# Decayed queries of a gated delta rule: scaled before their transposes, or after them by a matrix of exponentials

## The chip, the cores and the metric

The kernel runs on one core of one Trainium2 chip. The metric is the device time of one execution, in microseconds; three runs of the kernel before took 1568.45, 1568.95 and 1569.41 us, median 1568.95. Everything is float32 or the fp32r form of it.

## The reference, cut to what matters

A trunk of two layers over 256 tokens of width 1024. Layer 0 is sliding-window attention and a dense SwiGLU; layer 1 is a gated DeltaNet and a SwiGLU of 8 experts. The change is in the DeltaNet, in the decayed queries `q_dec` of the chunked delta rule (16 value heads of 128, 8 heads of q and k, each used by two value heads; chunks of 64 tokens):

```python
def chunk_gated_delta_rule(q, k, v, beta, g):
    ...
    gc = jnp.cumsum(g.reshape(bsz, nc, CHUNK, nh).transpose(0, 3, 1, 2), axis=-1)
    decay = jnp.exp(jnp.where(causal, gc[..., :, None] - gc[..., None, :], -jnp.inf))
    k_beta = k * beta[..., None]
    a_low = jnp.where(strict, jnp.einsum('bhnid,bhnjd->bhnij', k_beta, k) * decay, 0.0)
    t_inv = lax.linalg.triangular_solve(eye + a_low, ...)
    u = t_inv @ (v * beta[..., None])
    w = t_inv @ (k_beta * jnp.exp(gc)[..., None])
    attn_intra = jnp.einsum('bhnid,bhnjd->bhnij', q, k) * decay
    q_dec = q * jnp.exp(gc)[..., None]
    k_tail = k * jnp.exp(g_last[..., None] - gc)[..., None]

    def step(state, inp):
        q_n, u_n, w_n, a_n, kt_n, gl_n = inp
        v_new = u_n - w_n @ state
        o_n = q_n @ state + a_n @ v_new
        ...
```

The kernel takes chunks of 128 tokens instead of 64, so there are two blocks of tokens, and the state is passed on once. `q_dec` enters only in `q_n @ state`, so it is used in the second block alone, though it is made for both.

## The kernel before, in words

Each engine has its own program, written out by hand in the order in which it runs; engines meet in semaphores, and an engine that waits holds up all that stands behind it in its own program. Nothing reorders the work.

**The delta rule** runs in four groups of four value heads (`for g in range(GROUPS)`). A tile of "eight" is 128 x (8 x 128): two blocks of tokens (b) by four heads. In a group, in order: conv and SiLU of q, k, v in the layout with channels on partitions; transposes back, to tokens on partitions (`back_psum`); norms of q and k; `qk`, the normed q and k (2 heads of each in each block). Then TensorE makes

- R (L1831): ones times `gm`, so that every partition of banks 0 and 1 holds the row of gate sums; VectorE subtracts the column from it (L1179), takes the smaller of it and its negative (L1181), and ScalarE's Exp (L831) makes the decays `E`;
- eight transposes of `qk` (L1843) into banks 0 and 1, copied by ScalarE to `qkT` (L835);
- the products k by k and k by q (L1851) into banks 2 and 3;
- eight transposes of `qdec` (L1857) into banks 4 and 5, copied by ScalarE to `qdecT` (L840);
- transposes of T (L1864) into banks 0 and 1, one set for each block.

GpSimd multiplies `E` by beta to `EB` (L563), scales q by exp of the gate sum to `qdec` (helper `scaled`, L550), and masks `E` with the triangle (L568). VectorE multiplies the products by `EB` to `A` (L1211), cuts `T`, the first level of the inverse, from it (L1217), and multiplies the others by the masked `E` to `attnT` (L1221). Then come six levels that double the inverse (L1880, L1889, L1899), `new_values` (L1908, L1910), state and outputs (L1937, and L1939 with `qdecT`).

**Filling.** Between these steps TensorE works off other matmuls in units of four steps: the projections of this and the next group, and the output projections of the group before. `filling(n)` goes up to a count in the table `FILLED`. Each is a triple (L1470 to L1472): the weights are split in two fp32r parts, `whi` (a cast on ScalarE, L638) and `wlo` (the rest, a subtraction on VectorE, L959), by panels of 128 x 2048 in three slots. `ahead(n)` on ScalarE and VectorE says up to which panel each has split at that place of its program. The additions of output projections to X (L1143) stand on VectorE between two such splits, in groups 2 to 4, and later fillings wait for them.

The steps of the prediction touch the following waits and places: TensorE's waits at L1843, L1851, L1857 and L1864; ScalarE's stretch from L831 to the `ahead(2)` behind L840; GpSimd's stretch from L563 to L568; VectorE's `projected_v(g + 1)`, which writes `prj_v`, a tile in the same place of memory as `qdec`.

## Time and profile before

| what | value |
|---|---|
| median of three runs | 1568.95 us (1568.45 to 1569.41) |
| span of the profiled execution | 1563.7 us; the page gives no other time of it |
| TensorE (PE) busy | 1521.7 us, 97% of the span |
| VectorE (DVE) busy | 558.4 us, 36% |
| ScalarE (ACT) busy | 379.3 us, 24% |
| GpSimd (POOL) busy | 184.3 us, 12% |
| delta-rule groups | from about 325 to 650 us of the span |

The times of single instructions are from that one execution, and count from the start of its span. A busy time overlaps with that of the next instruction on TensorE, since matmuls are pipelined; the time that an instruction takes of TensorE is read from one start to the next. In a row of a timeline the first number is the start, the second how long the instruction (or the xN of them) took; what stands in brackets is how long its engine sat idle before it, and which instruction ended that.

### The profile page before, as it was taken

The page shows a single profiled execution, that of the slowest core. Times are in us where ns is not written, and L with a number is a line of the kernel's source. Part 1 is how long each engine was busy: PE and PEld are TensorE (multiplying, and loading weights), DVE is VectorE, ACT ScalarE, POOL GpSimd, SP SyncE. Part 2 cuts the span into 40 slices and gives each one's busy share as a digit, 9 for nine tenths or more (in the row PEclk, how much of TensorE's full clock was granted, in tenths as well). Part 3 has the DMA queues.
Part 4 walks back from the last instruction along what each step waited for, and adds up shares of the span by engine and source line. Part 5 has one row for each costly group of instructions (what it writes and reads, how often), then busy time and mean ns, then how long its engine had stood idle before and what let it go on. Part 6 is the DMA issues. An engine that isn't in the chain of part 4 may idle for free.

```text
span 1563.7 us, 34934 instructions
## 1 busy us (share of the span) xinstructions
PE 1521.7 (97%) x15639; PEld 1043.7 (67%) x15639; DVE 558.4 (36%) x803; ACT 379.3 (24%) x604; POOL 184.3 (12%) x182
## 2 busy tenths in 40 slices
PE   9999999999999998999999999999999999999997
PEld 7778888777777787733756765666657557556544
DVE  5754455585857666421212121121212112121113
ACT  5554344564645463210000000000000000000000
POOL 0100000134433325100000000000000000000100
PEclk9999999999999999999999999999999999999999
DMA  9237555542232300699999999999999999999991
GB/s 350 95 129 229 189 186 188 188 154 90 82 109 76 114 1 2 276 415 408 409 410 408 405 409 407 406 411 405 406 408 411 404 407 411 405 408 408 412 410 80
DMA packets 145354, 450.38 MB, mean 288 GB/s; under 512 B 10624, under 2 KB 41888, under 8 KB 130880
## 3 DMA queue, kind: packets, MB, share of 16 engines
q1 hardware_dynamic: 141680, 437.10, 72.5%
q0 software_dynamic: 3536, 11.14, 1.8%
q8 instruction: 123, 2.02, 0.5%
q14 instruction: 15, 0.12, 0.0%
HBM read 440.87 MB, written 7.34 MB: 287 GB/s over the span
## 4 chain that ended last, share of the span: by engine, by line
PE 87%; DVE 9%; ACT 1%; issue 1%; DMA 1%; POOL 1%; SPq 0%; POOLq 0%; DVEq 0%; ACTq 0%
PE banks L1980 37%; PE banks L1997 19%; PE banks L1470 8%; PE banks L1472 7%; PE banks L1471 7%; DVE cvall L1157 2%; DVE wlo L959 2%; PE banks L1899 1%; PE banks L1889 1%; PE banks L1880 1%; DMA raw<-in_attn_w_qkv_dram 1%; DVE T L1217 1%; PE banks L1937 1%; PE banks L1599 1%; PE banks L1908 0%
## 5 line engine op out<-in xcount | busy, mean ns | idle before, releaser
L1980 PE MATMUL banks<-ring,xg 128*32 128x512 f32 (+1 forms) x6144 | 585.0, 539 | 0.0
L1980 PEld LDWEIGHTS banks<-ring,xg 128*32 128x32 f32 x6144 | 288.2, 110 | 278.7 <-issue 267.9
L1292 DVE TENSOR_TENSOR ehid<-banks,esil 64x768 f32<-64x768 f32 (+1 forms) x64 | 89.4, 1396 | 722.6 <-ACT esil L888 722.2
L1997 PE MATMUL banks<-ring,ehT 128*32 128x256 f32 x5376 | 304.0, 379 | 1.2
L1997 PEld LDWEIGHTS banks<-ring,ehT 128*32 128x32 f32 x5376 | 231.8, 110 | 70.8 <-issue 17.6
L888 ACT ACTIVATE esil<-banks 64x1536 f32<-64x1536 f32 (+1 forms) x32 | 41.0, 1283 | 784.2 <-PE banks L1980 784.2
L959 DVE TENSOR_TENSOR wlo<-raw,whi 128x2048 fp32r<-128x2048 f32 x74 | 179.8, 2431 | 79.7 <-ACT whi L638 79.6
L1470 PE MATMUL banks<-whi,xhi 128*128 128x512 f32 x448 | 182.5, 407 | 5.8 <-DVE X L1143 2.8
L1472 PE MATMUL banks<-whi,xlo 128*128 128x512 f32 x448 | 175.2, 391 | 0.0
L1471 PE MATMUL banks<-wlo,xhi 128*128 128x512 f32 x448 | 174.9, 390 | 0.0
L638 ACT CAST whi<-raw 128x2048 fp32r<-128x2048 f32 x74 | 141.1, 1906 | 48.9 <-PE banks L1472 44.3
L1470 PEld LDWEIGHTS banks<-whi,xhi 128*128 128x128 f32 x448 | 84.1, 188 | 26.6 <-DVE X L1143 3.6
L1472 PEld LDWEIGHTS banks<-whi,xlo 128*128 128x128 f32 x448 | 84.1, 188 | 18.1
L1471 PEld LDWEIGHTS banks<-wlo,xhi 128*128 128x128 f32 x448 | 84.3, 188 | 15.1
L513 POOL TENSOR_SCALAR par<-par 128x4 f32<-128x4 f32 (+2 forms) x17 | 6.9, 404 | 460.0 <-ACT squares L652 245.4
L596 POOL TENSOR_TENSOR rowcol<-par 128x1 f32<-128x1 f32 x8 | 1.6, 203 | 379.8 <-ACT yrow L905 379.8
L604 POOL TENSOR_TENSOR rowcol<-par 128x1 f32<-128x1 f32 x7 | 1.3, 191 | 364.6 <-DVE next_rows L1349 364.6
L1157 DVE SCALAR_TENSOR_TENSOR cvall<-banks,par,cvall 128x255 f32<-128x255 f32 (+2 forms) x96 | 39.4, 474 | 0.6
L1247 DVE TENSOR_TENSOR TT<-TT,banks 128x128 f32<-128x128 f32 x96 | 22.1, 284 | 42.3 <-PE banks L1899 42.3
L1470 PE MATMUL banks<-whi,hhi 128*128 128x512 f32 x88 | 34.9, 397 | 1.4 <-DVE hlo L1087 1.4
L1471 PE MATMUL banks<-wlo,hhi 128*128 128x512 f32 x88 | 34.7, 395 | 0.0
L1472 PE MATMUL banks<-whi,hlo 128*128 128x512 f32 x88 | 34.7, 394 | 0.0
(312 smaller groups left out, 1255.5 us busy)
## 6 DMA issues: line engine op xcount, KB each, us to landing
ring<-in_moe_w_gate_dram SPq DMA_DIRECT2D x112, 1024.0 KB, 11.3
ring<-in_moe_w_up_dram SPq DMA_DIRECT2D x112, 1024.0 KB, 12.7
ring<-in_moe_w_down_dram SPq DMA_DIRECT2D x112, 1024.0 KB, 12.0
raw<-in_dn_w_in_dram SPq DMA_DIRECT2D x16, 1024.0 KB, 5.2
raw<-in_ffn_w_gate_dram SPq DMA_DIRECT2D x22, 512.0 KB, 4.1
raw<-in_ffn_w_up_dram SPq DMA_DIRECT2D x22, 512.0 KB, 5.0
raw<-in_ffn_w_down_dram SPq DMA_DIRECT2D x11, 1024.0 KB, 4.9
raw<-in_dn_w_in_dram SPq DMA_DIRECT2D x16, 512.0 KB, 4.5
```

What stands on the lines that cost most here:

```text
L638: act.copy(slot(whi, n, SPLIT), slot(raw, n, RAW)).then_inc(hi_ready, 1)
L888: act.activation(esil[64:P, :, 0:n_], src[0:64, :, 0:n_], ACT.Silu).then_inc(sem("esil_ready"), 1)
L959: dve.tensor_tensor(slot(wlo, n, SPLIT), slot(raw, n, RAW), slot(whi, n, SPLIT).bitcast(F32), ALU.subtract).then_inc(lo_ready, 1)
L1157: i = dve.scalar_tensor_tensor(out=cvall[:, t, s_:], in0=conv_src(t)[:, 0:SEQ - s_], scalar=tap(g, t, w), in1=cvall[:, t, s_:], op0=ALU.mu ...
L1217: dve.tensor_tensor(T[:, 4 * b:4 * b + 4, :], A[:, 4 * b:4 * b + 4, :], level0, ALU.mult)\
L1247: dve.tensor_tensor(t_, t_, d_, ALU.subtract).then_inc(sem("TT_ready"), 1)
L1292: i = dve.tensor_tensor(ehid[64 * s:64 * s + 64, 0:TILES * n_ // 2].rearrange("p (t k j) -> p t k j", t=TILES, k=k_), by_row(src, s), by_r ...
L1470: pe.matmul(ps, lhs_hi, wh, start=start, stop=False)
L1471: pe.matmul(ps, lhs_hi, wl, start=False, stop=False)
L1472: return pe.matmul(ps, lhs_lo, wh, start=False, stop=stop)
L1980: last = pe.matmul(bank[first_bank + t][TILE * q:TILE * (q + 1), 0:n_].rearrange("p (s c) -> p s c", s=2), xg[:, t, kt, :], w[q // 2][:, k ...
L1997: i = pe.matmul(token_tile(3, t, q, 256), eT[:, h_:h_ + TILE], w[:, at_:at_ + 256], start=first and m == 0 and k == 0 and t % 2 == 0, stop ...
```

## The change: what it does

The exponential of R is taken as it stands in banks 0 and 1, on every partition the row of gate sums: `gcrow`, two ScalarE instructions right behind the Exp of `E`. The queries are no longer scaled with tokens on partitions; `qdecT` is made with channels on partitions, from `qkT` times `gcrow`, by two GpSimd multiplies. With them go the GpSimd scaling to `qdec`, its eight transposes on TensorE and ScalarE's two copies. The transposes of `qk` go to banks 4 and 5, since banks 0 and 1 are still read, and no longer wait for `dec_ready`; those of T wait for `gcrow_ready`. `gcrow` has `qdec`'s place in memory, so `projected_v(g + 1)` waits for `qdecT_ready`; so does TensorE ahead of the outputs. GpSimd's mask now comes ahead of the new multiplies.

```diff
@@ -139,7 +139,7 @@
 
     def eight(name, kb):
         return at(name, 8 * P, W0 + kb)[:, :].rearrange("p (n f) -> p n f", n=8)
-    kbe, qdec = eight("kbe", 0), eight("qdec", 4)
+    kbe, gcrow = eight("kbe", 0), eight("gcrow", 4)
     oall = [at(f"oall{n}", TB * 512, W0 + 12 + 4 * n)[:, :].rearrange("p (b d) -> p b d", b=TB) for n in range(2)]
     onhi = at("onhi", 4 * SEQ, W0 + 20, F32R)
     onlo = at("onlo", 4 * SEQ, W0 + 24, F32R)
@@ -562,10 +562,16 @@
                     be = beta[:, b * VH + g * GH:b * VH + g * GH + GH].unsqueeze(2).broadcast_to([P, GH, P])
                     i = pool.tensor_tensor(EB[:, 4 * b:4 * b + 4, :], E[:, 4 * b:4 * b + 4, :], be, ALU.mult)
                 i.then_inc(sem("EB_ready"), 1)
-                pool.wait_ge(sem("qkn_ready"), g + 1)
-                scaled(g, 0, qdec, egc)
                 pool.wait_ge(sem("EB_ready"), g + 1)
                 pool.tensor_tensor(E, E, tb_("tri").unsqueeze(1).broadcast_to([P, 8, P]), ALU.mult).then_inc(sem("masked"), 1)
+                pool.wait_ge(sem("gcrow_ready"), g + 1)
+                pool.wait_ge(sem("qkT_ready"), g + 1)
+                for b in range(TB):
+                    by_heads = lambda t: t[:, 4 * b:4 * b + 4, :].rearrange("p (k r) f -> p k r f", r=2)
+                    q_ = qkT[:, 4 * b:4 * b + 2, :].unsqueeze(2).broadcast_to([P, 2, 2, P])
+                    i = pool.tensor_tensor(by_heads(qdecT), q_, by_heads(gcrow), ALU.mult)
+                i.then_inc(sem("qdecT_ready"), 1)
+                pool.wait_ge(sem("qdecT_ready"), g + 1)
                 pool.wait_ge(sem("A_ready"), g + 1)
                 even_columns(g, 1)
                 even_columns(g, 2)
@@ -829,16 +835,14 @@
                 gate_silu(g)
                 act.wait_ge(sem("dec_ready"), g + 1)
                 act.activation(E, E, ACT.Exp).then_inc(sem("decay_ready"), 1)
+                for b in range(TB):
+                    i = act.activation(gcrow[:, 4 * b:4 * b + 4, :], four(b), ACT.Exp)
+                i.then_inc(sem("gcrow_ready"), 1)
                 ahead(1)
                 act.wait_ge(sem("qkT_psum"), g + 1)
                 for b in range(TB):
-                    i = act.copy(qkT[:, 4 * b:4 * b + 4, :], four(b))
+                    i = act.copy(qkT[:, 4 * b:4 * b + 4, :], four(4 + b))
                 i.then_inc(sem("qkT_ready"), 1)
-
-                act.wait_ge(sem("qdT_psum"), g + 1)
-                for b in range(TB):
-                    i = act.copy(qdecT[:, 4 * b:4 * b + 4, :], four(4 + b))
-                i.then_inc(sem("qdT_ready"), 1)
                 ahead(2)
                 for lv in range(1, LEVELS):
                     u = g * (LEVELS - 1) + lv - 1
@@ -1254,6 +1258,7 @@
                         dve.wait_ge(sem("s_psum"), g + 1)
                         dve.tensor_copy(S, bank[3].rearrange("p (h d) -> p h d", h=GH)).then_inc(sem("S_ready"), 1)
                     elif g + 1 < GROUPS:
+                        dve.wait_ge(sem("qdecT_ready"), g + 1)
                         projected_v(g + 1)
                         ahead(9)
 
@@ -1837,10 +1842,9 @@
                 i.then_inc(sem("back_psum"), 1)
                 filling(3)
                 pe.wait_ge(sem("qkn_ready"), g + 1)
-                pe.wait_ge(sem("dec_ready"), g + 1)
                 for b in range(TB):
                     for t in range(4):
-                        i = pe.transpose(bank[b][:, t * P:(t + 1) * P], qk[:, 4 * b + t, :], ident)
+                        i = pe.transpose(bank[4 + b][:, t * P:(t + 1) * P], qk[:, 4 * b + t, :], ident)
                 i.then_inc(sem("qkT_psum"), 1)
                 filling(4)
                 pe.wait_ge(sem("qkT_ready"), g + 1)
@@ -1852,19 +1856,15 @@
                                       start=True, stop=True)
                 i.then_inc(sem("kk_psum"), 1)
                 filling(5)
-                pe.wait_ge(sem("scaled"), 3 * g + 1)
-                for m in range(8):
-                    i = pe.transpose(bank[4 + m // 4][:, m % 4 * P:(m % 4 + 1) * P], qdec[:, m, :], ident)
-                i.then_inc(sem("qdT_psum"), 1)
                 filling(6)
 
+                pe.wait_ge(sem("gcrow_ready"), g + 1)
                 for b in range(TB):
                     pe.wait_ge(sem("T0_ready"), 2 * g + b + 1)
                     for h in range(GH):
                         i = pe.transpose(bank[b][:, h * P:(h + 1) * P], T[:, 4 * b + h, :], ident)
                     i.then_inc(sem("TT0_psum"), 1)
                 filling(7)
-                pe.wait_ge(sem("qdT_ready"), g + 1)
                 pe.wait_ge(sem("attn_ready"), g + 1)
                 for lv in range(1, LEVELS):
                     u = g * (LEVELS - 1) + lv - 1
@@ -1913,7 +1913,7 @@
                 pe.wait_ge(sem("TT_ready"), 4 * (LEVELS - 1) * (g + 1))
                 pe.wait_ge(sem("vb_ready"), g + 1)
                 new_values(0)
-                pe.wait_ge(sem("scaled"), 3 * g + 3)
+                pe.wait_ge(sem("scaled"), 2 * g + 2)
                 for m in range(8):
                     i = pe.matmul(bank[4 + m // 4][:, m % 4 * P:(m % 4 + 1) * P], kbe[:, m, :], TT[:, m, :], start=True, stop=True)
                 i.then_inc(sem("wT_psum"), 1)
@@ -1927,6 +1927,7 @@
                         new_values(1)
                         filling_late(2)
                     pe.wait_ge(sem("v_ready"), g * TB + b + 1)
+                    pe.wait_ge(sem("qdecT_ready"), g + 1)
                     if b == 0:
                         for h in range(GH):
                             i = pe.matmul(bank[3][:, h * P:(h + 1) * P], ktail[:, h, :], vnew[:, h, :], start=True, stop=True)
```

GpSimd, the first group, from EB on; the order of the kernel before (-) and of the changed one (+). `par` holds the small tables (beta, exponentials), `tabs` the triangle, `Ac` the even columns of A.

```order
 L563 TENSOR_TENSOR EB<-E,par 128x512 x2
-L550 TENSOR_TENSOR qdec<-qk,par 128x512 x2
-L568 TENSOR_TENSOR E<-E,tabs 128x1024
+L566 TENSOR_TENSOR E<-E,tabs 128x1024
+L572 TENSOR_TENSOR qdecT<-qkT,gcrow 128x512 x2
 L556 COPY Ac_111<-A 128x512
```

The scaling ahead of the mask is gone, and two multiplies stand behind it, ahead of the first copies of A's columns.

ScalarE, the first group, from the table load for Exp on, in the kernel before:

```order
L831 ACT_TABLE_LOAD
L831 ACTIVATE E<-E 128x1024
L638 CAST whi<-raw 128x2048
L835 COPY qkT<-banks 128x512 x2
L840 COPY qdecT<-banks 128x512 x2
L638 CAST whi<-raw 128x2048
```

and in the changed one:

```order
L837 ACT_TABLE_LOAD
L837 ACTIVATE E<-E 128x1024
L839 ACTIVATE gcrow<-banks 128x512 x2
L644 CAST whi<-raw 128x2048
L844 COPY qkT<-banks 128x512 x2
L644 CAST whi<-raw 128x2048
```

The two exponentials of `gcrow` stand ahead of the cast and the copy of `qkT`; the two copies to `qdecT`, behind it, are gone.

TensorE, the first group, the transposes ahead of those of T (with the semaphores that each waits for), in the kernel before:

```order
L1472 MATMUL banks<-whi,xlo 128x512
L1857 MATMUL banks<-tabs,qdec 128x128 [waits scaled]
L1857 MATMUL banks<-tabs,qdec 128x128 x7
L1470 MATMUL banks<-whi,xhi 128x512
L1471 MATMUL banks<-wlo,xhi 128x512
L1472 MATMUL banks<-whi,xlo 128x512
L1864 MATMUL banks<-tabs,T 128x128 [waits T0_ready]
```

and in the changed one:

```order
L1477 MATMUL banks<-whi,xlo 128x512
L1475 MATMUL banks<-whi,xhi 128x512
L1476 MATMUL banks<-wlo,xhi 128x512
L1477 MATMUL banks<-whi,xlo 128x512
L1865 MATMUL banks<-tabs,T 128x128 [waits T0_ready,gcrow_ready]
```

The two triples around the eight transposes stand next to each other, and the same number of triples lies ahead of T's transposes.

## Rows read from the trace of the kernel before

**Rows 1.** The page, the chain of work that ended last, shares of the span by engine.

```profile
PE 87%; DVE 9%; ACT 1%; issue 1%; DMA 1%; POOL 1%; SPq 0%; POOLq 0%; DVEq 0%; ACTq 0%
```

**Rows 2.** Waits of TensorE, 325 to 660 us: waiter, releaser: us in total, times, longest.

```profile
PE banks L1864 <- DVE T L1217: 4.2, 8, 0.9
```

**Rows 3.** Timeline, TensorE, second group: start, us, engine, line, op, tiles, count [idle before].

```profile
417.40 0.40 PE L1472 MATMUL banks<-whi,onlo 128*128 128x512 f32 x1
...
417.65 1.99 PE L1851 MATMUL banks<-qkT 128*128 128x256 f32 x8
...
422.42 0.50 PE L1470 MATMUL banks<-whi,xhi 128*128 128x512 f32 x1 [1.38 <-DVE X L1143]
...
423.21 1.03 PE L1857 MATMUL banks<-tabs,qdec 128*128 128x128 f32 x8
...
424.00 0.47 PE L1470 MATMUL banks<-whi,xhi 128*128 128x512 f32 x1
...
427.48 0.66 PE L1864 MATMUL banks<-tabs,T 128*128 128x128 f32 x4 [0.49 <-DVE T L1217]
```

**Rows 4.** Timeline, ScalarE, second group.

```profile
413.77 1.06 ACT L831 ACTIVATE E<-E 128x1024 f32<-128x1024 f32 x1
...
414.74 1.89 ACT L638 CAST whi<-raw 128x2048 fp32r<-128x2048 f32 x1
...
416.53 1.06 ACT L835 COPY qkT<-banks 128x512 f32<-128x512 f32 x2
```

**Rows 5.** Timeline, VectorE, second group.

```profile
416.19 2.93 DVE L959 TENSOR_TENSOR wlo<-raw,whi 128x2048 fp32r<-128x2048 f32 x1
...
421.07 1.28 DVE L1143 TENSOR_TENSOR X<-X,banks 128x512 f32<-128x512 f32 x2 [1.95 <-PE banks L1472]
...
422.28 3.22 DVE L959 TENSOR_TENSOR wlo<-raw,whi 128x2048 fp32r<-128x2048 f32 x1
...
425.42 1.27 DVE L1211 TENSOR_TENSOR A<-banks,EB 128x512 f32<-128x512 f32 x2
```

**Rows 6.** Timeline, GpSimd, second group.

```profile
414.91 2.06 POOL L563 TENSOR_TENSOR EB<-E,par 128x512 f32<-128x512 f32 x2 [1.61 <-ACT E L831]
...
416.94 4.08 POOL L550 TENSOR_TENSOR qdec<-qk,par 128x512 f32<-128x512 f32 x2
...
420.99 2.36 POOL L568 TENSOR_TENSOR E<-E,tabs 128x1024 f32<-128x1024 f32 x1
```

**Rows 7.** GpSimd, instructions by line and shape: busy us, mean ns of one, idle before.

```profile
L580 POOL TENSOR_TENSOR oall<-oall,ngain 128x512 f32<-128x512 f32 x8 | 10.1, 1285 | 0.0
...
L550 POOL TENSOR_TENSOR kbe<-qk,par 128x512 f32<-128x512 f32 x8 | 8.2, 1038 | 0.0
```

**Rows 8.** Timeline, first group: VectorE, GpSimd and TensorE around the splits.

```profile
342.13 2.93 DVE L959 TENSOR_TENSOR wlo<-raw,whi 128x2048 fp32r<-128x2048 f32 x1
...
342.88 3.08 POOL L550 TENSOR_TENSOR qdec<-qk,par 128x512 f32<-128x512 f32 x1
...
344.99 3.12 DVE L959 TENSOR_TENSOR wlo<-raw,whi 128x2048 fp32r<-128x2048 f32 x1
...
345.92 3.08 POOL L550 TENSOR_TENSOR qdec<-qk,par 128x512 f32<-128x512 f32 x1
...
348.97 2.38 POOL L568 TENSOR_TENSOR E<-E,tabs 128x1024 f32<-128x1024 f32 x1
...
349.34 3.66 DVE L1217 TENSOR_TENSOR T<-A,tabs 128x512 f32<-128x512 f32 x2
...
351.95 0.66 PE L1864 MATMUL banks<-tabs,T 128*128 128x128 f32 x4 [0.93 <-DVE T L1217]
```

**Rows 9.** Timeline, TensorE, fourth group.

```profile
592.75 0.50 PE L1470 MATMUL banks<-whi,onhi 128*128 128x512 f32 x1 [0.24 <-DVE X L1143]
...
597.85 0.66 PE L1864 MATMUL banks<-tabs,T 128*128 128x128 f32 x4 [0.63 <-DVE T L1217]
```

**Rows 10.** TensorE in a stretch of the second group: us, busy, granted clock, DMA share, GB/s.

```profile
416.00:432.00 16.00, 13.74 (x86) 1.00 0.37 132
```

## The prediction

> **What bounds the kernel now.** I read the shares of the chain first, then TensorE's waits in the delta-rule stage, then the timelines of the four engines in one group, side by side. TensorE carries 87% of the chain that ended last [rows 1], so time taken off TensorE pays unless TensorE then stands waiting. Around this change it does wait: in the four groups it sits idle before the transposes of T (L1864) eight times, twice in a group, 4.2 us in all, each time for VectorE's T [rows 2]. The reader is to see that the transposes that go lie just ahead of those waits: in the second group they start at 423.21, and T's start at 427.48 after 0.49 us of idle [rows 3]. So two clocks run side by side: TensorE's own list of matmuls, and the chain that delivers T through VectorE. The later one decides, and that is T.
>
> What holds T? A, which T is cut from, starts at 425.42, right behind a split of weights (wlo) that was issued at 422.28 and took 3.22 us. The split at 416.19 took 2.93 [rows 5]. The reader is to set GpSimd beside it: GpSimd's EB ends at 414.91 + 2.06 = 416.97, and the first split ends 2.15 later; its mask of E ends at 420.99 + 2.36 = 423.35, and the second split ends at 425.50, again 2.15 later [rows 5, 6]. The other way round, a GpSimd multiply issued at 342.88 while a split ran to 342.13 + 2.93 = 345.06 took 3.08 us, ending 0.90 behind the split, and the next of the same kind met the next split in the same way [rows 8]; undisturbed ones take 1.04 [rows 7]. Hence 2.15 us of a split behind GpSimd's release, and a blocked GpSimd instruction ends 0.14 sooner after release than its full length. The two additions to X, which read PSUM, run at 0.64 each beside the mask: they take no part in it.
>
> The Trainium skill says the same on its page "SBUF — State Buffer", section "Who interferes with whom": a VectorE instruction with two SBUF inputs and a GpSimd instruction that reads SBUF exclude each other for a whole instruction, whoever issues first. This trace agrees, by the 3.22 and 3.08 us above; the rule matters since it makes a reordering of GpSimd's work decide when VectorE delivers T.
>
> **The change part by part.**
>
> TensorE, removed: 8 transposes in each of 4 groups. From the start of the first to the next matmul is 424.00 - 423.21 = 0.79 us [rows 3], 3.16 us in all. I credit none of it, since T comes later than TensorE in all four groups; what is late next is T itself.
>
> ScalarE, moved: two copies of 512 leave a place where ScalarE was waiting anyway, and two exponentials of 512 elements from PSUM enter a full queue, between the exponential of E and a cast. No row has that exponential; the one of E, of 1024 elements, pushes the next instruction by 414.74 - 413.77 = 0.97 us [rows 4], and I take 0.97 for the pair. The ends: nothing, if the queue had slack there, and 1.06, the full length of E's. It had no slack: cast and copy follow without idle, and the copy of qkT ends at 416.53 + 1.06 = 417.59, while the products of qkT start on TensorE at 417.65, in step behind the matmul of 417.40 [rows 3, 4]. So the products start 0.97 later, at 418.62. Behind them in TensorE's queue stand the output projections that VectorE's X waits for, so X moves from 421.07 to 422.04, and the split behind it is asked for at 423.25 instead of 422.28 [rows 5]. The pair uses the exponential that is already in place, so I charge no table load.
>
> GpSimd, moved: the mask goes ahead, the scaling goes, and two multiplies of 512 (qkT by gcrow) come behind the mask. What does one cost? Where one operand is constant along a row, 1.04 (kbe); where neither is, 1.285 (oall) [rows 7]. The new one has no constant operand, so I take 1.285; 1.04 is the lower end, and as upper end, since no row has a head's q read twice against a full second operand, twice the 1.04, 2.08. Second group: the mask is asked for at 416.94, is blocked to 416.19 + 2.93 = 419.12, and ends at 419.12 + 2.36 - 0.14 = 421.34. Two multiplies, 0.03 of overlap between them, end at 421.34 + 2.54 = 423.88. That is after 423.25, so the split waits, and ends at 423.88 + 2.15 = 426.03 against 425.50: **0.53 later**. A, T and T's transposes move with it, to 428.01. TensorE would be there at 427.48 - 0.49 + 0.97 - 0.79 = 427.17, so it waits about 0.8 us instead of 0.49. The third group repeats the second (same durations), 0.53 again. Fourth: the old transposes stood inside a wait for X, so that X alone sets when TensorE goes on, 592.75 + 0.97 = 593.72; it reaches T's transposes at 597.85 - 0.63 + 0.97 = 598.19, and T is there at 597.85 + 0.53 = 598.38 [rows 9]: 0.53.
>
> First group: two splits stand back to back and no X between them. The mask takes its turn between them, 345.06 + 2.38 - 0.14 = 347.30; the second split ends at 349.45 (before: 344.99 + 3.12 = 348.11); the first multiply is blocked to there and ends at 349.45 + 1.285 - 0.14 = 350.59. T, asked for 349.34 - 348.11 = 1.23 behind the split, comes at 350.68, just after the second multiply has taken its place, and waits to 350.59 + 1.25 = 351.84. Before, T waited for the mask, to 348.97 + 2.38 = 351.35 [rows 8]. **0.49 later.** TensorE waited 0.93 there, and is freed of 0.79 more, so a products' delay of at most 0.97 stays inside.
>
> The rest costs nothing here: the transposes of qk no longer wait for E's input, which was not what they waited for; the waits added at VectorE's projected v and at the outputs ask for products done by about 424, and stand behind seven levels of work. Ac's first copies wait for A, as before.
>
> After T every instruction follows T: the levels start from it, in all groups. **Sum: 0.49 + 3 x 0.53 = 2.08 us.** The profiled execution's span would go from 1563.7 to 1565.8. The median of the runs, 1568.95, is 5.25 above that span, and the part around the span is untouched: 1568.95 + 2.08 = **1571.0**. Within its own terms the forecast reaches from 0.1 (multiplies of 1.04: 421.34 + 2.05 = 423.39 against 423.35, and nearly nothing in the first group) to about 3 us.
>
> [...] TensorE's granted clock is 1.00 in the stretch that holds these waits, its upper level of 2.4 GHz, with 2.26 of 16 us idle and 1.38 the longest [rows 3, 10]; the change adds one idle stretch of 0.97 and stretches others by less than that. I charge nothing for the clock. [...]
>
> **The rivals.**
>
> 1. *The exponentials don't reach the products of qkT* (ScalarE runs early enough, or they cost far less). Then the split is asked for at 422.28 as now, gets its turn behind the first multiply, 421.34 + 1.285 = 422.63, and ends at 424.78: 0.72 earlier, three times, against 0.49 lost in the first group: -1.7 us, 1567.3. For it: the copies of ScalarE that go. Against it: the 0.06 us between copy and products [rows 3, 4].
>
> 2. *TensorE's list is what counts*, and all 3.16 us come off: 1565.8. For it: 87% of the chain. Against it: eight waits for T [rows 2]; it would need T to come 0.8 us sooner in each group. It is the nearest to "the change takes away work, so time goes".
>
> 3. *Slower: GpSimd's new multiplies are longer than any row here.* The place is the split ahead of A, the price is two multiplies in each group, 0.2 us a group for each 0.1 us of one. From 1.43 us on (1.285 + 0.14) the total passes 3.1 us; at 2.08 the products end at 421.34 + 4.13 = 425.47, the split at 427.62, 2.1 later a group, 8 us in all: 1577. For it: a new pattern of reads, of which no row tells. Against it: q was read twice in the same way by the old scaling, whose undisturbed length is that of kbe.
>
> 4. *The turns at the port fall otherwise.* In the first group T misses its turn by 0.1 us (350.68 against 350.56). If it gets in first, it comes 0.7 earlier than before, and the sum is about +0.9: inside the forecast's own range. That the change does not do what it says I hold for excluded as to work: the 32 transposes are gone from TensorE's list.
>
> **How the numbers follow.** Forecast (1569.0 to 1572.0 of its own) 63%; rival 1, 12%; rival 2, 6%; rival 3, 19%, spread from 1571.5 to 1577. 0.2%, 3.1 us, is about what a measurement of this kernel can tell from no change. Faster by more than that is rival 2 alone, 0.06; slower is rival 3 but for its lower end, 0.17; the rest, 0.77, is within it. The range reaches down past rival 1 to 1567.0 and up to 1573.6, a part of the way into rival 3; outside are rival 2 and the upper two thirds of rival 3.
>
> **What the profile after would show.** Right: TensorE idle by about 1 us before the products of qkT in the second to fourth group, where it now has none; GpSimd's mask ending about 2 us sooner and two multiplies of 1.28 behind it; the split ahead of A starting its wait at 423.2 and ending about 0.5 later; T's transposes waiting longer than now. Wrong: no wait before the products (rival 1); no waits for T, and the stage 3 us shorter (rival 2); multiplies near 2 us (rival 3); or a granted clock below 1.00 between the groups' transposes.

## The result, and the profile after

The changed kernel takes 1571.42 us (median of 21 runs, 1569.25 to 1574.39); the kernel before, measured again beside it, 1569.41 us (21 runs, 1567.23 to 1570.90). The ratio is 1.0014, 95% interval 1.0008 to 1.0020: 2.2 us slower, between 1.3 and 3.1. That is inside the 0.2% that I called no change, and inside the range; the forecast had said 2.08 us slower.

The profiled execution of the changed kernel has a span of 1569.4 us. Its waits on TensorE, 325 to 670 us (waiter, releaser: us in total, times, longest), beside [rows 2]:

```profile
PE banks L1865 <- DVE T L1221: 5.3, 8, 1.8
...
PE banks L1855 <- ACT qkT L844: 2.8, 4, 0.8
```

The second line is new: TensorE now waits for the copy of qkT ahead of the products. The first has grown from 4.2 to 5.3 us. Here is the second group on the four engines (start, duration), to be laid beside [rows 3 to 6]; its transposes of qk start at 415.20 and not at 415.37, so 0.17 is to be added to a time here before it is compared with one of before.

```profile
413.60 1.06 ACT L837 ACTIVATE E<-E 128x1024 f32<-128x1024 f32 x1
414.56 1.07 ACT L839 ACTIVATE gcrow<-banks 128x512 f32<-128x512 f32 x2
415.52 1.92 ACT L644 CAST whi<-raw 128x2048 fp32r<-128x2048 f32 x1
417.32 1.08 ACT L844 COPY qkT<-banks 128x512 f32<-128x512 f32 x2
...
421.89 1.28 DVE L1147 TENSOR_TENSOR X<-X,banks 128x512 f32<-128x512 f32 x2 [2.94 <-PE banks L1477]
423.09 2.72 DVE L963 TENSOR_TENSOR wlo<-raw,whi 128x2048 fp32r<-128x2048 f32 x1
425.73 1.27 DVE L1215 TENSOR_TENSOR A<-banks,EB 128x512 f32<-128x512 f32 x2
...
416.88 4.30 POOL L566 TENSOR_TENSOR E<-E,tabs 128x1024 f32<-128x1024 f32 x1
421.14 2.51 POOL L572 TENSOR_TENSOR qdecT<-qkT,gcrow 128x512 f32<-128x512 f32 x2
...
415.20 1.03 PE L1847 MATMUL banks<-tabs,qk 128*128 128x128 f32 x8
418.45 1.99 PE L1855 MATMUL banks<-qkT 128*128 128x256 f32 x8 [0.82 <-ACT qkT L844]
427.88 0.63 PE L1865 MATMUL banks<-tabs,T 128*128 128x128 f32 x4 [0.94 <-DVE T L1221]
428.84 0.66 PE L1865 MATMUL banks<-tabs,T 128*128 128x128 f32 x4 [0.33 <-DVE T L1221]
```

What is to be seen ("the port" is from here on what a VectorE instruction with two inputs in SBUF and a GpSimd instruction exclude each other from; an instruction is "asked for" where its row starts, and its length includes the wait for the port): the exponentials push the cast of weights and the copy of qkT back by 0.96; the products of qkT follow, the additions to X follow, the split of weights ahead of A is asked for at 423.09 + 0.17 = 423.26; GpSimd's second multiply ends at 421.14 + 2.51 = 423.65, and the split, 2.72 us long instead of 2.28, ends at 425.81, 2.16 behind it. A comes 425.73 + 0.17 - 425.42 = 0.48 later than before.

In the first group no additions to X stand between the splits, and T itself misses its turn: it is asked for at 350.04, 0.11 behind the start of the second multiply, and its two instructions take 2.75 us, where they take 1.74 in the second group.

```profile
350.04 2.75 DVE L1221 TENSOR_TENSOR T<-A,tabs 128x512 f32<-128x512 f32 x2
...
349.93 1.25 POOL L572 TENSOR_TENSOR qdecT<-qkT,gcrow 128x512 f32<-128x512 f32 x1
```

The whole price is read from one group's first matmul of R to the next one's. Before and after, for groups three and four:

```profile
494.28 1.88 PE L1831 MATMUL banks<-gm,tabs 128*128 128x512 f32 x4
579.47 1.88 PE L1831 MATMUL banks<-gm,tabs 128*128 128x512 f32 x4
```

```profile
494.60 1.88 PE L1836 MATMUL banks<-gm,tabs 128*128 128x512 f32 x4
580.27 1.88 PE L1836 MATMUL banks<-gm,tabs 128*128 128x512 f32 x4
```

85.19 us before, 85.67 after: 0.48 more. Read in this way from all the timelines (in us; the second column from the first group to the second, the fifth from R of the fourth group to its matmul of S with qdecT; the sixth and seventh from the transposes of qk to the first of the products and to the first transposes of T, second group):

```
kernel                 1 to 2   2 to 3   3 to 4   4, R to S   to products   to T    ratio to before (95%)
before                 73.88    85.19    85.19    50.40       2.28          12.11   1
after                  74.36    85.67    85.67    50.88       3.25          12.68   1.0014 (1.0008-1.0020)
exps_behind            74.31    84.46    84.42    50.74       2.28          11.45   0.9986 (0.9977-0.9995)
one_block              73.32    84.74    84.72    49.95       2.77          11.76   0.9989 (0.9980-0.9999)
one_block_behind       73.35    84.42    84.44    50.84       2.28          11.45   0.9986 (0.9977-0.9995)
no_products            73.32    85.25    85.21    52.90       3.25          12.23   0.9999 (0.9990-1.0008)
before_exps            73.90    85.34    85.26    52.95       3.33          12.55   1.0010 (1.0001-1.0019)
before_no_transposes   73.83    85.24    85.17    52.85       2.28          12.12   1.0002 (0.9993-1.0011)
before_one_block       72.89    84.29    84.26    50.55       2.28          11.19   0.9975 (0.9966-0.9985)
late_product           72.64    84.18    84.16    48.76       2.28          11.26   0.9967 (0.9955-0.9979)
double_products        76.15    87.88    88.13    53.28       3.25          13.68   1.0052 (1.0036-1.0067)
```

Four times 0.48 is 1.92 us, within the interval of the runs. The two profiled spans differ by 5.7 us; the rest of it has no edited instruction in it (the last section).

### The profile page after: what moved, and what is told of

It is laid out like the page before. It is cut to its first block, busy times and chain, and to the rows that moved or that the text cites. A ratio compares the mean times of both kernels' runs of the same rounds, so it can differ in the third digit from the quotient of the medians.

```text
span 1569.4 us, 34885 instructions
## 1 busy us (share of the span) xinstructions
PE 1521.6 (97%) x15607; PEld 1086.7 (69%) x15607; DVE 557.9 (36%) x803; ACT 379.3 (24%) x604; POOL 185.2 (12%) x182
## 4 chain that ended last, share of the span: by engine, by line
PE 87%; DVE 8%; ACT 2%; issue 1%; DMA 1%; POOL 1%; SPq 0%; POOLq 0%; DVEq 0%; ACTq 0%
PE banks L1981 37%; PE banks L1998 19%; PE banks L1475 7%; PE banks L1477 7%; PE banks L1476 7%; DVE cvall L1161 2%; PE banks L1899 1%; DVE wlo L963 1%; PE banks L1889 1%; PE banks L1880 1%; PE banks L1549 1%; ACT whi L644 1%; DMA raw<-in_attn_w_qkv_dram 1%; PE banks L1938 1%; PE banks L1604 1%
## 5 line engine op out<-in xcount | busy, mean ns | idle before, releaser
L1981 PEld LDWEIGHTS banks<-ring,xg 128*32 128x32 f32 x6144 | 335.6, 110 | 234.5 <-issue 136.1
L1998 PE MATMUL banks<-ring,ehT 128*32 128x256 f32 x5376 | 309.6, 379 | 2.7 <-issue 1.8
```

The lines of the kernel that those rows point to most:

```text
L1981: last = pe.matmul(bank[first_bank + t][TILE * q:TILE * (q + 1), 0:n_].rearrange("p (s c) -> p s c", s=2), xg[:, t, kt, :], w[q // 2][:, k ...
L1998: i = pe.matmul(token_tile(3, t, q, 256), eT[:, h_:h_ + TILE], w[:, at_:at_ + 256], start=first and m == 0 and k == 0 and t % 2 == 0, stop ...
```

## The experiments

**What does each half of the change cost by itself?** The exponentials, put into the kernel before:

```diff
                 act.activation(E, E, ACT.Exp).then_inc(sem("decay_ready"), 1)
+                for b in range(TB):
+                    act.activation(qdecT[:, 4 * b:4 * b + 4, :], gm[:, 4 * b:4 * b + 4, :], ACT.Exp)
```

> The kernel before, with two exponentials of 512 elements added on ScalarE behind that of E (from gm, into the place of qdecT, which is overwritten later), nothing else. It prices the exponentials by themselves. Theory: TensorE waits about 0.8 us before the products of qkT in groups two to four; the split ahead of A is asked for 0.8 later, still inside its wait for the mask, so A and T don't move, but TensorE now reaches T's transposes 0.3 us after T: group to group 85.5 us against 85.19, in all about +1.0 (first group 0). Rival (the whole 0.8 passes on): 86.0 a group, +2.5 to +3. Rival (hidden): 85.2, 0.

Measured: the ratio says +1.6 us (0.2 to 3.0). TensorE waits 0.90 us before the products, and its first transposes of T come 0.44 later (12.55 against 12.11), as expected; yet a group is only 0.15 and 0.07 us longer, not 0.3. The timelines of before_exps and, below, of before show why:

```profile
422.53 2.28 DVE L961 TENSOR_TENSOR wlo<-raw,whi 128x2048 fp32r<-128x2048 f32 x1
424.74 1.28 DVE L1213 TENSOR_TENSOR A<-banks,EB 128x512 f32<-128x512 f32 x2
...
427.12 0.60 PE L1866 MATMUL banks<-tabs,T 128*128 128x128 f32 x4
427.87 0.66 PE L1866 MATMUL banks<-tabs,T 128*128 128x128 f32 x4 [0.15 <-DVE T L1219]
```

```profile
428.53 0.33 PE L1864 MATMUL banks<-tabs,T 128*128 128x128 f32 x1 [0.40 <-DVE T L1217]
```

The second set of T's transposes had a wait of 0.40 of its own, and that takes up the lateness of the first: from the transposes of qk (414.57 and 415.37) to the second set it is 13.30 against 13.16, 0.14 more, which is what the group shows. The split is no longer blocked (2.28 us) and A is 0.12 later. So TensorE late at T's first set is nearly free; VectorE's A is what sets the end. The rival that all of the 0.8 passes on is out by the groups (85.34 and 85.26, not 86.0); the ratio alone, +1.6 with up to 3.0 in its interval, would not exclude it.

The transposes, taken out of the kernel before, with ScalarE's wait for them; ScalarE still copies the banks, so the second block's outputs lack the decayed queries:

```diff
-                act.wait_ge(sem("qdT_psum"), g + 1)
...
                 filling(5)
-                pe.wait_ge(sem("scaled"), 3 * g + 1)
-                for m in range(8):
-                    i = pe.transpose(bank[4 + m // 4][:, m % 4 * P:(m % 4 + 1) * P], qdec[:, m, :], ident)
-                i.then_inc(sem("qdT_psum"), 1)
                 filling(6)
```

> The kernel before without the 32 transposes of qdec on TensorE (ScalarE still copies the banks to qdecT, and what it copies is not the decayed queries, so the second block's outputs are wrong by their part). It prices the transposes by themselves. Theory: T decides, so group to group stays at 85.2 us, TensorE waiting for T 1.3 us instead of 0.5; in all within 0.3 of before. Rival (TensorE's list decides): 84.4 a group, -3.2 us in all.

Measured: 85.24 and 85.17 us a group, T at 12.12, ratio 1.0002. TensorE's wait for T has grown by what the transposes took, from 0.49 to 1.36 in the second group:

```profile
427.35 0.66 PE L1859 MATMUL banks<-tabs,T 128*128 128x128 f32 x4 [1.36 <-DVE T L1216]
```

Thirty-two transposes, 3.16 us of TensorE, are worth nothing at this place. Rival 2 of the prediction is out.

**The exponentials behind the copy.** In the changed kernel, the two lines of gcrow stand behind `qkT_ready` instead of ahead of `ahead(1)`:

```diff
                 act.activation(E, E, ACT.Exp).then_inc(sem("decay_ready"), 1)
-                for b in range(TB):
-                    i = act.activation(gcrow[:, 4 * b:4 * b + 4, :], four(b), ACT.Exp)
-                i.then_inc(sem("gcrow_ready"), 1)
                 ahead(1)
...
                 i.then_inc(sem("qkT_ready"), 1)
+                for b in range(TB):
+                    i = act.activation(gcrow[:, 4 * b:4 * b + 4, :], four(b), ACT.Exp)
+                i.then_inc(sem("gcrow_ready"), 1)
```

> The changed kernel, with the two exponentials of gcrow on ScalarE moved from ahead of the weight cast to behind the copy of qkT. Theory (the exponentials delay the products of qkT, these delay X, X delays the request for the split, and so the split falls behind GpSimd's second multiply): TensorE's wait of 0.82 us before the products goes; the split ahead of A is asked for about 1 us sooner and gets its turn between the two multiplies; T's transposes in the second and third group come 0.7 us sooner than before the change (1.2 sooner than after it). From one group's R to the next: 84.5 us, against 85.19 before and 85.67 after. The first group keeps its 0.5 loss. In all -1.7 us against the kernel before. Rival (the multiplies on GpSimd alone make the loss, wherever the exponentials stand): the group stays at 85.6 to 85.7 us, +2 in all. Rival (the copies and exponentials don't matter, the loss is in the changed wait or bank): no change against after.

Measured: 84.46 and 84.42 us a group against 84.5 expected, the first group as in the changed kernel (74.31), ratio 0.9986, 2.2 us faster than before (0.8 to 3.6; 1.7 expected). The fourth group doesn't show its part in this profile: 50.74, at a granted clock of 0.91 between 600 and 620 us, where before had 1.00. VectorE and GpSimd in the second group:

```profile
422.54 2.47 DVE L963 TENSOR_TENSOR wlo<-raw,whi 128x2048 fp32r<-128x2048 f32 x1
424.93 1.28 DVE L1215 TENSOR_TENSOR A<-banks,EB 128x512 f32<-128x512 f32 x2
...
421.59 4.58 POOL L572 TENSOR_TENSOR qdecT<-qkT,gcrow 128x512 f32<-128x512 f32 x2
```

The split now gets in between the two multiplies, which take 4.58 us together instead of 2.51. The 0.96 us of ScalarE, that by themselves cost 0.1 a group, cost 1.2 a group in the changed kernel (85.67 - 84.46), since they decide which turn at the port the split gets.

**One block.** `qdecT` is read for the second block of tokens alone, so half of it is made for nothing, before and after. In the changed kernel:

```diff
-                for b in range(TB):
+                for b in (1,):
                     i = act.activation(gcrow[:, 4 * b:4 * b + 4, :], four(b), ACT.Exp)
...
-                for b in range(TB):
+                for b in (1,):
                     by_heads = lambda t: t[:, 4 * b:4 * b + 4, :].rearrange("p (k r) f -> p k r f", r=2)
```

> The changed kernel, with gcrow and the multiply made for the second block of tokens alone (the first block's are never read): one exponential and one GpSimd multiply a group instead of two. Theory: TensorE's wait before the products falls from 0.82 to about 0.35; the split ahead of A is asked for 0.5 us later than before the change, just after the single multiply has ended, and isn't blocked; T's transposes 0.5 us sooner than before in groups two and three (group to group 84.7 us), 0.6 sooner in the first, where T finds the port free, 0.3 in the fourth, where TensorE is then the later one. In all -1.9 us against before. Rival (only TensorE's own list counts): the same time as after, since that list is the same. Rival (GpSimd has no part in it): half of the loss, about +1.

Measured: 84.74 and 84.72 us (expected 84.7), the first group 0.56 faster than before (expected 0.6), the split 2.28 to 2.29 us in the second to fourth group and so never blocked, ratio 0.9989: -1.7 us.

> The changed kernel with both edits: one exponential and one multiply a group, the exponential behind the copy of qkT. Theory: no wait before the products; the split waits for the single multiply's end by 0.3 us; T 0.7 us sooner than before in groups two and three (84.45 us from group to group), 0.65 in the first, 0.6 in the fourth: -2.7 us against before, the fastest of these. Rival (each edit gains alone and they add up): -3.7.

Both edits together give 84.42 and 84.44 us a group, as expected (84.45), and 73.35 in the first, 0.53 faster where 0.65 was expected; in all 0.9986, -2.2 us, where -2.7 was expected. The fourth group's 50.84 is again with a clock of 0.91. They don't add up (-3.7): in the later groups one block gains nothing more once the exponentials stand behind (84.42 against 84.46), since the split then waits for the one multiply, 2.47 us long, as it waited in exps_behind for the first of two. With one block alone that multiply has ended when the later split is asked for.

**The multiplies left out.** The exponentials go straight to qdecT's place and are used there, so the queries are missing from the outputs of the second block; the waits for `qdecT_ready` become waits for `gcrow_ready`:

```diff
-                pool.wait_ge(sem("gcrow_ready"), g + 1)
-                pool.wait_ge(sem("qkT_ready"), g + 1)
-                for b in range(TB):
...
-                    i = pool.tensor_tensor(by_heads(qdecT), q_, by_heads(gcrow), ALU.mult)
...
-                    i = act.activation(gcrow[:, 4 * b:4 * b + 4, :], four(b), ACT.Exp)
+                    i = act.activation(qdecT[:, 4 * b:4 * b + 4, :], four(b), ACT.Exp)
```

> The changed kernel without GpSimd's two multiplies: the exponentials are written in qdecT's place and used there, so the queries are left out of the outputs of the second block. Theory: TensorE still waits 0.82 us before the products, and X is as late as in the changed kernel, but the split ahead of A starts when asked for, 0.95 later than before, with nothing to wait for, where before it waited 1.07 for the mask: T's transposes within 0.1 us of before in groups two to four (85.2 us from group to group), and sooner in the first group by about 0.6 (A behind the split, T finds the port free). In all -0.6 against before. Rival (the delay of the products passes on by itself): the group stays at 85.67, +1.9 in all.

Measured: 85.25 and 85.21 us a group, with TensorE's wait of 0.82 before the products still there, and the first group 0.56 faster. So of the 0.48 us that a later group loses, 0.42 to 0.46 goes with the multiplies. Beside exps_behind this says where each counts: in the first group the multiplies alone make the loss (74.31 with the exponentials out of the way, 73.32 without the multiplies, 73.88 before), in the later groups the loss needs both. The ratio, 0.9999, is -0.2 us (-1.6 to +1.3), not clear of the -0.6 expected.

**The kernel before, one block alone.**

```diff
-                scaled(g, 0, qdec, egc)
+                scaled(g, 0, qdec, egc, (1,))
...
-                for b in range(TB):
+                for b in (1,):
                     i = act.copy(qdecT[:, 4 * b:4 * b + 4, :], four(4 + b))
...
-                for m in range(8):
+                for m in range(4, 8):
                     i = pe.transpose(bank[4 + m // 4][:, m % 4 * P:(m % 4 + 1) * P], qdec[:, m, :], ident)
```

> The kernel before, with the scaling to qdec, its transposes and its copy made for the second block of tokens alone (the first block's are never read): one GpSimd multiply, four transposes and one copy a group instead of two, eight and two. Theory (GpSimd's occupancy ahead of the split is what counts): the mask ends about 1 us sooner, the split ahead of A is asked for at the same time and waits 0.1 instead of 1.07; T 0.85 us sooner in groups two and three (84.35 us from group to group, TensorE then close to being the later one), 1.0 in the first, 0.6 in the fourth: -3.3 us against before. Rival (TensorE's list counts): half of the transposes' price, -1.6.

Measured: 84.29 and 84.26 us a group, the first 0.99 faster, ratio 0.9975: -3.9 us. It still has 16 transposes that the changed kernel has not, and is 0.4% faster than that. Its GpSimd and VectorE:

```profile
415.31 3.09 POOL L550 TENSOR_TENSOR qdec<-qk,par 128x512 f32<-128x512 f32 x1
418.35 2.37 POOL L568 TENSOR_TENSOR E<-E,tabs 128x1024 f32<-128x1024 f32 x1
...
420.65 2.28 DVE L959 TENSOR_TENSOR wlo<-raw,whi 128x2048 fp32r<-128x2048 f32 x1
```

The mask ends at 420.72, where the split is asked for at 420.65, and the split has its bare length.

**The multiply behind the split.** In the changed kernel one exponential behind the copy and one multiply, which now stands behind the first copy of A's columns; the two buffers of these change places, since the one at 52 KB may be overwritten by then and the one at 54 KB, where the second block's queries lie, not.

```diff
-    Ac = [at(f"Ac{n}", 8 * 64, W0 + kb)[:, :].rearrange("p (n f) -> p n f", n=8) for n, kb in enumerate((52, 54))]
+    Ac = [at(f"Ac{n}", 8 * 64, W0 + kb)[:, :].rearrange("p (n f) -> p n f", n=8) for n, kb in enumerate((54, 52))]
...
+                pool.wait_ge(sem("A_ready"), g + 1)
+                even_columns(g, 1)
                 pool.wait_ge(sem("gcrow_ready"), g + 1)
                 pool.wait_ge(sem("qkT_ready"), g + 1)
-                for b in range(TB):
+                for b in (1,):
...
                 pool.wait_ge(sem("qdecT_ready"), g + 1)
-                pool.wait_ge(sem("A_ready"), g + 1)
-                even_columns(g, 1)
                 even_columns(g, 2)
```

> The changed kernel with one exponential behind the copy of qkT, and one multiply (second block alone) that stands behind the first copy of A's columns instead of ahead of A; the two buffers of A's columns change places, so that the first doesn't lie on the queries. Theory (only what GpSimd has in hand ahead of the split counts): the split ahead of A is never blocked in groups two to four, T's transposes there 1.0 us sooner than before the change, and TensorE nearly as late as T: group to group 84.2 us (one_block_behind 84.43, before 85.19, after 85.67); first group as one_block (73.3). In all -3.2 us against before. Rival (the multiply costs the same wherever it stands, by holding up the first level): 84.4 or more.

Measured: 84.18 and 84.16 us a group (expected 84.2), the first group 72.64 (expected 73.3, so 0.7 better), ratio 0.9967 (0.9955 to 0.9979): -5.2 us, the fastest of all, and more than the -3.2 expected.

The extra is not in T. From R to T's first transposes the first group takes 16.30 us here and 16.31 in one_block_behind, and T's two instructions take 1.75 in both. It comes behind T, at the split that follows the first additions to TT. VectorE, GpSimd and TensorE there in one_block_behind, and then in late_product:

```profile
354.71 3.18 DVE L963 TENSOR_TENSOR wlo<-raw,whi 128x2048 fp32r<-128x2048 f32 x1
...
354.70 4.09 POOL L550 TENSOR_TENSOR ktail<-qk,par 128x512 f32<-128x512 f32 x2
...
358.15 1.11 PE L1899 MATMUL banks<-Pc,Tc 64*128 64x64 f32 x16 [0.76 <-DVE Pc L1240]
```

```profile
354.49 2.53 DVE L963 TENSOR_TENSOR wlo<-raw,whi 128x2048 fp32r<-128x2048 f32 x1
...
353.83 4.08 POOL L550 TENSOR_TENSOR kbe<-qk,par 128x512 f32<-128x512 f32 x2
```

In one_block_behind GpSimd takes its turn 0.01 us ahead of the split, which waits for a whole scaling. Moving the multiply has shifted GpSimd's work, so that the split meets a scaling two thirds done, is 0.65 shorter, and TensorE no longer waits 0.76 for Pc behind it. The same split is 2.52 instead of 3.18 in the fourth group, whose 48.76 us compare with the 49.95 of one_block (both at a clock of 1.00). In the second and third group it is as much shorter and nothing comes of it, by their length. This is read from the traces, after the fact; no run changes that split's turn alone, so the cause of the extra is not shown as the rest is.

The multiply itself, in the second group, is the one that waits now (1.73 us instead of 1.28):

```profile
425.36 1.73 POOL L574 TENSOR_TENSOR qdecT<-qkT,gcrow 128x512 f32<-128x512 f32 x1
```

**The multiplies twice**, the extra ones into ktail's place:

```diff
+                    pool.tensor_tensor(by_heads(ktail), q_, by_heads(gcrow), ALU.mult)
                     i = pool.tensor_tensor(by_heads(qdecT), q_, by_heads(gcrow), ALU.mult)
```

> The changed kernel with each GpSimd multiply made twice (the extra ones into ktail's place, which is overwritten later): 2.5 us more of GpSimd a group, between the mask and the first copy of A's columns. Theory (at the port the engines take turns by the instruction): the split still gets its turn behind the second multiply, so A is no later than in the changed kernel; the third multiply then runs while A is made, the fourth has its turn just ahead of T, so that T comes about 1.1 us later: group to group 86.8 us against 85.67 after. Rival (GpSimd's whole work ahead of A counts): 2.5 us later, 88.2.

Measured: 87.88 and 88.13 us a group, ratio 1.0052 (+8.1 us). The theory's 86.8 is missed by more than a microsecond, and the length is near the rival's 88.2; but it doesn't come about in the rival's way. This kernel's second group:

```profile
424.93 2.75 DVE L964 TENSOR_TENSOR wlo<-raw,whi 128x2048 fp32r<-128x2048 f32 x1
427.59 1.27 DVE L1216 TENSOR_TENSOR A<-banks,EB 128x512 f32<-128x512 f32 x2
428.90 2.75 DVE L1222 TENSOR_TENSOR T<-A,tabs 128x512 f32<-128x512 f32 x2
...
424.24 1.28 POOL L573 TENSOR_TENSOR qdecT<-qkT,gcrow 128x512 f32<-128x512 f32 x1
425.48 3.34 POOL L572 TENSOR_TENSOR ktail<-qkT,gcrow 128x512 f32<-128x512 f32 x1
...
430.74 0.77 PE L1866 MATMUL banks<-tabs,T 128*128 128x128 f32 x4 [1.94 <-DVE T L1222]
435.65 0.69 PE L1881 MATMUL banks<-TT,Ac 128*64 128x64 f32 x16
```

The split takes its turn behind the second multiply, and is as long as in the changed kernel (2.75 against 2.72); the third multiply waits for it; T waits for the fourth (2.75 against 1.74 us) and comes 1.0 us later, as expected. So here the engines take turns by the instruction. The other 1.2 to 1.5 us of these two groups come behind T, where TensorE's granted clock fell, after the idle 1.94 us, to its lower level (in this kernel, columns: stretch, length, busy, granted clock):

```profile
430.00:434.00 4.00, 3.07 (x12) 0.64 0.54 209
```

The matmuls between T's transposes and the first level ran slower there: from the transposes of T to the first level it is 435.65 - 430.74 = 4.91 us, in the changed kernel 431.50 - 427.88 = 3.62. The theory had no term for that.

## Why the prediction was right, point by point

- *T decides, not TensorE's list*: right, by before_no_transposes (0.0 for 3.16 us of transposes).
- *The exponentials push the products by 0.97, X and the split's request with them*: the products start at 418.45 + 0.17 = 418.62, as worked out, and the request comes at 423.26 (423.25).
- *The mask*: its end is 416.88 + 4.30 + 0.17 = 421.35 (421.34). *The multiplies* take 2.51 us (2.54; the price of 1.285 for one was the right row to go by, not 1.04), and end at 423.82 (423.88). *The split* ends at 425.98 (426.03), and T is 0.48 to 0.57 later (0.53).
- *First group 0.49, the others 0.53 each, 2.08 in all*: 0.48 in each, 1.92. The first group goes the way worked out: T misses its turn behind the second multiply. T's first transposes are 0.57 late in the second group, the second set 0.48, and the second set is what passes on. That it has a wait of its own was missing in the working, and it is why before_exps was expected twice as dear as it is.
- *TensorE waits in the fourth group for 0.2 us* (598.19 against 598.38): it waits 0.20.
- *Rival 1* (exponentials not in the way) was no description of this kernel, but of exps_behind, and its 84.47 us a group (85.19 - 0.72) is what that shows; the total there is -2.2 and not -1.7. *Rival 2* and *rival 3* are out, the latter by the multiplies' 2.51 us. *Rival 4* (T gets in first) did not come, by 0.11 us in the profiled execution, as narrow as worked out (0.12); one_block, where T finds the port free, gains 0.56 in this group instead of losing 0.48.
- *The clock*: charged at nothing, and the four groups' 0.48 each have nothing of it. But the reasoning behind it did not hold. It went by one stretch of the second group; in the first, the idle before T's transposes grew from 0.93 to 1.85 us, within the 0.97 allowed for, and the clock fell to its lower level right after (below). A clock below 1.00 between a group's transposes stood among the prediction's signs of being wrong, and it came. That it cost nothing there is luck: in double_products the same fall cost 1.3 us of a group.
- *Median against span*: I laid the span of before, 1563.7, beside the median, and called the 5.25 us between them what lies around it. The profiled execution of the changed kernel took 1571.24 us with a span of 1569.4, so 1.8 is what lies around. If as much lies around the span of before, its profiled execution took 1565.5 and was quicker than any of its 21 timed runs. It doesn't touch the difference forecast.

## What to carry to other kernels

Work that is taken off the busiest engine is worth its length less what that engine then waits more: look at the instruction behind the edit, and at whom it waits for. Where GpSimd and VectorE both read SBUF, an edit moves the turns, and an instruction of 1.3 us in hand at the wrong moment, or one ahead of a copy on a third engine, costs or gains more than its length; put such work where VectorE reads PSUM or waits. And ask of every tile which part of it is read: half of this one was not, and leaving it out of the kernel before gave 3.9 us, more than the 3.16 us of transposes that the change takes away.

## What the runs showed of the hardware

- A VectorE subtraction of two SBUF tiles (2.28 us alone) and GpSimd multiplies exclude each other, by the instruction and in turns: the subtraction took 2.72 and 2.47 us when a multiply was in hand as it was asked for (changed kernel, exps_behind), 2.28 with none; the mask, 2.37 alone, took 4.30 when asked for during a split. Additions that read PSUM went on at 0.64 each beside the multiplies.
- TensorE's granted clock fell to its lower level in places that differ between profiled executions: in the changed kernel in the first group, right after 1.85 us of idle before T's transposes, and for longer in the router stage than before the change. These are the changed kernel's stretches, and then the one of before that answers to the last:

```profile
352.00:356.00 4.00, 3.66 (x14) 0.58 0.35 120
652.00:664.00 12.00, 11.57 (x60) 0.72 1.03 410
```

```profile
652.00:664.00 12.00, 11.75 (x64) 0.86 1.03 411
```

  The one in the first group cost nothing, since the levels waited for VectorE there anyway (its 74.36 is 0.48 more, as the others). Idle of that length alone doesn't bring it: exps_behind has 2.44 us at the same place, and before_no_transposes 1.83, without it. In the fourth group, where few matmuls fill the levels, it is dear: the 52.9 us of no_products, before_exps and before_no_transposes against 50.4 all go with a clock of 0.83 between 600 and 620 us, in kernels whose edits differ. It is hardly in every execution: before_no_transposes loses 2.45 us there in its profile, while its runs give +0.3 (-1.1 to +1.7). With one profile of each, how often it falls in each kernel stays open, and with it whether it adds to the 1.92 us in the runs (2.2).
- Of the 5.7 us between the two profiled spans, 1.9 is the four groups; the first group began 0.6 sooner, 1.6 more came in the router stage and 2.8 more in the expert stage, whose code is the same. None of it is claimed as the change's doing: 21 runs of each give 2.0 between their medians.
